# One whole 128x128 score matmul per head in place of two pieces

## What was changed

In `pe_keys` the two matmuls of a head, one for query tokens 64 to 127 against all key tokens and one for the first 64 of both, become one matmul over all 128 key tokens and 128 query tokens. It also writes the block of key tokens 64 to 127 with query tokens 0 to 63, which VectorE still doesn't read. `hs(hd)` is the slice of head `hd`, `hd*128` to `hd*128+128`.

```diff
             for hd in range(4):
-                b0 = hd * 128
-                e.matmul(bank(1)[:, b0 + 64:b0 + 128], KT[c][:, b0:b0 + 128], QT[c][:, b0 + 64:b0 + 128], start=True, stop=True)
-                ins = e.matmul(bank(1)[0:64, b0:b0 + 64], KT[c][:, b0:b0 + 64], QT[c][:, b0:b0 + 64], start=True, stop=True)
+                ins = e.matmul(bank(1)[:, hs(hd)], KT[c][:, hs(hd)], QT[c][:, hs(hd)], start=True, stop=True)
             ins.then_inc(s_sc.h, s_sc.tick((st, c)))
```

## What the kernel has to compute

```python
CHUNK, HG_HEADS, HG_DK, HG_DV = 64, 4, 128, 128
def step(state, inp):
    qb, kb, vb, gb = inp                                   # (B, H, C, dim)
    cum = jnp.cumsum(gb, axis=-2)                          # log decay from chunk start
    o_inter = jnp.einsum("bhtk,bhkv->bhtv", qb * jnp.exp(cum), state)
    diff = cum[:, :, :, None, :] - cum[:, :, None, :, :]   # (B, H, t, s, DK)
    decay = jnp.exp(jnp.where(mask, diff, -jnp.inf))       # mask: s <= t
    scores = jnp.einsum("bhtk,bhsk,bhtsk->bhts", qb, kb, decay)
    o_intra = jnp.einsum("bhts,bhsv->bhtv", scores, vb)
    last = cum[:, :, -1:, :]
    new_state = (jnp.exp(last[:, :, 0, :])[..., None] * state
                 + jnp.einsum("bhsk,bhsv->bhkv", kb * jnp.exp(last - cum), vb))
    return new_state, o_inter + o_intra
```

## Where the time went without the edit

| | |
|---|---|
| time, median of 3 runs | 2188.7 us |
| time of the profiled execution's span | 2186.9 us |
| TensorE busy | 2069.1 us (95%) |
| TensorE weight loads | 981.6 us (45%) |
| VectorE busy | 1413.9 us (65%) |
| ScalarE busy | 1165.5 us (53%) |
| share of TensorE in the chain of waits | 83% |
| L436, 128x64 score matmuls, all | 128 of 203 ns, 26.0 us busy |
| L437, 64x64 score matmuls, all | 128 of 220 ns, 28.1 us busy |

### Its profile

How to read it: one execution, slowest core, us unless ns; L and a number is a source line. 1 busy time by engine, 2 the same in 40 slices (tenths; PEclk the granted TensorE clock), 3 DMA queues, 4 the chain that set the end, 5 groups by cost and what they waited for, 6 DMA issues and landing times.

```text
span 2186.9 us, 30574 instructions; the slowest of 8 cores (2174.8 to 2186.9 us)
## 1 busy us (share of the span) xinstructions
PE 2069.1 (95%) x10176; PEld 981.6 (45%) x10176; DVE 1413.9 (65%) x1859; ACT 1165.5 (53%) x1504; POOL 113.7 (5%) x182
## 2 busy tenths in 40 slices
PE   5989999899999999999898899989999999999995
PEld 2535445354444444444354444534444444444442
DVE  6466384656799259944775656566569952997276
ACT  2575437662777157723447652575447731875055
POOL 0000000000000000000000000000000000000005
PEclk9999999999999999999999999999999999999997
DMA  9354443536445474365453533424344345524534
GB/s 185 81 133 80 76 92 68 95 56 93 68 68 75 67 114 74 50 98 93 64 102 59 92 73 68 87 58 78 68 87 78 52 80 102 94 53 72 89 68 154
DMA packets 56715, 182.81 MB, mean 84 GB/s; under 512 B 5099, under 2 KB 22251, under 8 KB 44790
## 3 DMA queue, kind: packets, MB, share of 16 engines
q0 software_dynamic: 23408, 140.89, 40.2%
q1 hardware_dynamic: 33158, 39.98, 6.4%
HBM read 304.91 MB, written 16.82 MB: 147 GB/s over the span
## 4 chain that ended last, share of the span: by engine, by line
PE 83%; ACT 5%; DVE 5%; issue 3%; DMA 2%; SPq 0%; DVEq 0%; ACTq 0%; POOLq 0%
PE ps L642 28%; PE ps L352 24%; PE ps L662 14%; PE ps L484 5%; PE ps L613 5%; PE ps L690 2%; DVE arena L1182 1%; ACT L819 1%; ACT arena L819 1%; PE ps L384 1%; PE ps L385 1%; ACT arena L890 1%; PE ps L734 1%; PE ps L437 1%; DMA ws_sb<-wpk 1%
## 5 line engine op out<-in xcount | busy, mean ns | idle before, releaser
L642 PE MATMUL ps<-h_sb,ws_sb 128*128 128x512 bf16 x2816 | 609.1, 379 | 0.0
L352 PE MATMUL ps<-h_sb,ws_sb 128*128 128x512 bf16 x1792 | 429.6, 394 | 37.6 <-ACT arena L824 24.0
L1402 DVE SCALAR_TENSOR_TENSOR arena<-arena,cv_sb 128x1024 f32<-128x1024 bf16 x352 | 433.5, 1281 | 41.6 <-ACT arena L1008 38.6
L642 PEld LDWEIGHTS ps<-h_sb,ws_sb 128*128 128x128 bf16 x2816 | 275.6, 98 | 332.2
L662 PE MATMUL ps<-arena,ws_sb 128*128 128x512 bf16 x1408 | 307.8, 379 | 0.0
L768 ACT ACTIVATE arena<-x_sb 128x1024 bf16<-128x1024 f32 x88 | 92.8, 1055 | 376.0 <-DVE x_sb L1409 263.6
L352 PEld LDWEIGHTS ps<-h_sb,ws_sb 128*128 128x128 bf16 x1792 | 177.7, 101 | 256.5 <-issue 74.1
L1003 ACT ACTIVATE arena<-ps 128x1024 bf16<-128x1024 f32 x176 | 180.0, 1023 | 105.4 <-PE ps L642 102.5
L1008 ACT ACTIVATE arena<-ps,cv_sb 128x1024 f32<-128x1024 f32 x176 | 211.6, 1203 | 18.9 <-DVE arena L1378 18.9
L662 PEld LDWEIGHTS ps<-arena,ws_sb 128*128 128x128 bf16 x1408 | 137.7, 98 | 166.2
L1480 POOL DMA_DIRECT2D ws_sb<-wpk x152 | 80.4, 532 | 1956.5 <-PE ps L352 766.3
(11 more groups left out here) (150 smaller groups left out, 2117.5 us busy)
## 6 DMA issues: line engine op xcount, KB each, us to landing
ws_sb<-wpk POOLq DMA_DIRECT2D x92, 1024.0 KB, 10.6
ws_sb<-wpk POOLq DMA_DIRECT2D x32, 704.0 KB, 8.4
ws_sb<-wpk POOLq DMA_DIRECT2D x16, 768.0 KB, 8.8
x_sb<-xT SPq DMA_DIRECT2D x32, 256.0 KB, 10.3
outT<-arena SPq DMA_DIRECT2D x32, 256.0 KB, 2.7
ws_sb<-wpk POOLq DMA_DIRECT2D x12, 512.0 KB, 8.1
arena<-scr_rs SPq DMA_DIRECT2D x11, 512.0 KB, 5.4
scr_u<-arena SPq DMA_DIRECT2D x8, 512.0 KB, 5.9
```

Source lines behind the costliest of these rows:

```text
L352: ins = e.matmul(out, w_, r_, start=i == 0, stop=i == len(pairs) - 1)
L642: ins = e.matmul(bank(2 * p + t), wv[:, kc, hs(ji)], hh[kc][t], start=kc == 0, stop=kc == 7)
L1402: e.scalar_tensor_tensor(out=ac, in0=z[:, k:k + T], scalar=cvc(l, C_FW + (gv * 22 + j) * 3 + k), in1=ac, op0=ALU.mult, op1=ALU.add).then_i ...
```

## Timing with the edit

New time over old: 0.9948, so faster.

The kernel with the change takes 2171.9 us (median of 5 runs, 2171.5 to 2175.0) against 2188.7 us before. The ratio to the kernel before is 0.9948, 95% interval 0.9935 to 0.9961: 0.5% faster, about 11 us, not the 1.1% forecast. The profiled execution's span is 2169.7 us (before 2186.9 us).

A forecast was written before the change was run, and what follows sets the result against it. The prediction took TensorE to bound the recurrence stages: 32 chunks saving 0.88 us give 28.2 us, four first chunks' savings turn into waiting, leaving 24.6 us. Taking 24.5 us off 2188.7 gave 2164 us, range 2154 to 2178 us.

The forecast's parts named there:

- The sign: Whole kernel: forecast faster, 2188.7 to 2164 us, 1.1%; chance 0.96 of landing within 2% either way.
- TensorE's saving per chunk: Score matmuls of each chunk: 1.11 us down to 0.23 us, saving 0.88 us, 28.2 us for 32 chunks.
- The cause of that price: Score matmuls: alternating 128-wide and 64-wide weights seems to cost about 0.14 us per matmul against 0.06 us.
- What is given back at the start of a stage: First chunk of four stages: outer products wait for the transposed keys' eviction, so its saving becomes waiting; 24.6 us remain.
- That TensorE sets the pace in all the other chunks: Recurrence stage: TensorE busy 15.00 of 15.00 us, so time cut there leaves the kernel, 28 x 0.88 us.
- The clock, the strongest rival named: All four recurrence stages: clock stays at 0.84, costing 46 us, ending about 2206 us, 0.8% slower; no separate chance given.

## Looking back

### Why the prediction was wrong

The change made the kernel 0.5% faster (ratio 0.9948, about 11 us), where 1.1% (24.5 us) was forecast. The sign and the price of the work were right; the term for what is given back was mis-sized, 3.5 us for what measured 16.2 us.

- **TensorE's saving per chunk, right.** The forecast took 0.88 us a score group, 28.2 us in all. The group went from 1.11 to 0.22 us, and TensorE's busy time fell by 28.7 us.
- **The cause of that price, right as a guess and then shown.** The forecast said that the alternation of 128-wide and 64-wide weights "seems to cost" it. With two matmuls per head kept and both given 128-wide weights, the group took 0.24 us and the kernel was as fast as with whole matmuls (ratio 0.9941). With the narrow pieces kept but put behind the wide ones, two changes of width instead of eight, it took 0.45 us. That is 0.11 us for each change at full clock. The narrow ones among themselves started 0.03 us apart, as the wide ones did, so it is not the narrow matmul that is dear. The Trainium skill, page "TensorEngine Tiling (Array Packing)", section "Key Properties", says that changing the tiling mode drains TensorE; a price of 0.11 us at each change between the forms `128*128` and `128*64` fits that, though the traces show the price and not the drain.
- **What is given back at the start of a stage, half right.** The forecast said that the first chunk's saving turns into a wait for the eviction of the transposed keys, four times 0.88 us, 3.5 us. The mechanism is right, but the outer product that waits is that of chunk 1, and the score groups of chunks 0 and 1 both lie ahead of it. ScalarE and VectorE work through the last gate's decays in the meantime, and reach that eviction at the same time however fast TensorE was: from the first transposes to the gate matmuls behind it, it took 11.27 us before and 11.25 us after. With the whole matmul in chunks 0 and 1 alone the kernel was as fast as before (ratio 1.000, 0.998 to 1.002) and that stretch as long (44.4 us over four stages, 44.5 before), and with it in chunks 2 to 7 alone the kernel was as fast as with the whole change (0.9949). So 7.1 us are lost here.
- **That TensorE sets the pace in all the other chunks, wrong; this is the step that failed.** The forecast read 15.00 busy us of 15.00 as a stretch in which time taken out of TensorE comes out of the kernel. It is so only down to the next chain. Three times a stage, in chunks 1, 3 and 5, TensorE's sum of squares over a head needs a bank that a logarithm on ScalarE must read first, and the logarithm ends 2.5 us after the gate group: tanh 0.60, table load 1.28, logarithm 0.60. Before, TensorE had 3.3 us of other work in between (1490.08 to 1493.38 us), 1.11 of it the score group, and the wait had about 0.3 us to spare and was nowhere to be seen. The change took 0.89 us out. A pair of chunks, with two score groups in it, came down by 1.07 us and not by 1.78; there are two such pairs in a stage, and 5.7 us were lost in the eight. Behind them the group of chunk 7 came to nothing: the gate matmuls after it wait for ScalarE and VectorE, and from the outer product of chunk 6 to them it took 10.64 us before and 10.61 us after. That is 3.4 us lost in the four stages. With the pieces put back in chunks 3, 5 and 7 alone, the wait for the logarithm (5.7 us) disappeared, a pair took 0.17 us more for 0.89 us more work, and the end of the stages 0.2 us more for 3.6 us. That kernel's time (ratio 0.9968, 0.9927 to 1.001) is too uncertain to show it; the trace does.
- **The clock, the strongest rival named, didn't come.** It was to stay at 0.84 through all stages, taken as 60 us each (they measured 67 before). The mean granted clock of the slowest core was 0.974 before and 0.975 after, and 1.00 in the stretch from 200 to 215 us in both.

28.5 - 7.1 - 5.7 - 3.4 = 12.3 us. The interval of the ratio is 8.5 to 14.2 us, and the recurrence stages became 14.2 us shorter in the traces; the 1.9 us above 12.3 lie where the granted clock is low behind the waits, and what they come from stays open. The main cause of the outcome is this: the change removed 0.89 us of changes of weight width per chunk, 28.5 us in all, and more than half of it, 16.2 us, went into stretches in which chains of ScalarE and VectorE set the time, because their slack behind TensorE was smaller than the cut. What was not tried is to move those chains, so that the rest of the gain comes out.

### What to carry to other kernels

Don't alternate weights of different widths on TensorE: here a computed and unread block with full-width weights was cheaper by 0.89 us per eight matmuls than a smaller product, and grouping by width took out 0.66 us of it. And when an engine is busy all through a stretch, a cut on it is worth no more than the slack of the next chain: for each semaphore that it waits on, compare when the releaser ended with when the waiting instruction started in the trace before, and count how many shortened groups lie between the point where that chain starts and the wait.

### What was not expected of the hardware

- 128x64 matmuls with full-width weights, each with a weight load of its own, started every 0.03 us, half the 0.06 us of 128x128 ones (four in 0.22 us). Splitting a matmul in two cost nothing measurable, 0.24 us against 0.22 for the four heads.
- A wait costs more than the idle column says. Ahead of the sum of squares it showed 0.46 us, and the pair of chunks lost 0.71 us. The record of a matmul runs on after the next one could have started (a 128x512 one is 0.38 us long where eight, from 1491.64 to 1493.38 us, take 0.22 us each), so that the first 0.16 us of a wait are hidden in it. And behind the wait the next matmul started 0.33 us after the sum of squares, where it was 0.21 us before. The Trainium skill, page "Perfetto Trace Analysis", section "Tensor Engine Instruction (MATMUL, LD_WEIGHTS)", says that the ends of TensorE's instructions in a profile are estimated; these rows, which overlap by 0.16 us, don't contradict it. From start to start is what can be added up.
- Behind the waits at the start of a stage the granted clock is low for a stretch whose length differs between cores of one execution. In ten microseconds of the last stage it was 0.51 on core 1 before (1488 to 1498 us), nearly all of it the lower of the two levels, and 0.83 on core 5 (1478 to 1488 us). TensorE had waited 1.48 and 2.41 us ahead of it on both, and the stage was 2.4 us longer on core 1.
